# Decoder block on eight cores: three early tiles in the down projection, four split blocks per up slab, and the bf16 copy of f on GpSimd

## What was changed

It makes three edits.

- The down projection begins with the first 16 blocks of three tiles (`DN_EARLY` = 3) where it began with two. Tile 2's product is thereby cut in two like those of tiles 0 and 1, and six slabs, D0 to D5, are of the `dna` kind (six of eight blocks split), where four were.
- In the up slabs four of eight blocks are split, where five were.
- The bf16 copy of f moves from DVE to POOL. DVE made it one pair of tiles later, between its other work; POOL makes it right behind the product, and ahead of the low part.

```diff
-DN_FIRST = 16
+DN_FIRST, DN_EARLY = 16, 3
...
     plan("dna", 0, 1, DN_FIRST)
     plan("ln2s", 0, 1)
-    plan("dna", 1, 1, DN_FIRST)
+    for i in range(1, DN_EARLY):
+        plan("dna", i, 1, DN_FIRST)
     for t in range(KT):
-        plan("dn", t, t >= 2, FT if t >= 2 else FT - DN_FIRST)
+        plan("dn", t, t >= DN_EARLY, FT if t >= DN_EARLY else FT - DN_FIRST)
...
-MIX = {"cq": 6, "q": 6, "og": 8, "ga": 8, "gb": 8, "up": 5, "dna": 6, "dn": 8}
+MIX = {"cq": 6, "q": 6, "og": 8, "ga": 8, "gb": 8, "up": 4, "dna": 6, "dn": 8}
...
-                    first, last = (0, DN_FIRST) if name == "dna" else (DN_FIRST if n < 2 else 0, FT)
-                    mm = own(tile("dna", n) if n < 2 else t, slice(0, OWN), [f_sb[:, k, :] for k in range(FT)],
+                    first, last = (0, DN_FIRST) if name == "dna" else (DN_FIRST if n < DN_EARLY else 0, FT)
+                    mm = own(tile("dna", n) if n < DN_EARLY else t, slice(0, OWN), [f_sb[:, k, :] for k in range(FT)],
...
                 nc.gpsimd.tensor_tensor(f_sb[:, i, :], conv_v[i % 2][:, :], conv_g[i % 2][:, :], ALU.mult).then_inc(sm["f_ok"], 1)
+                po.wait_ge(sm["f_ok"], i + 1)
+                nc.gpsimd.tensor_copy(f_b[:, i, :], f_sb[:, i, :]).then_inc(sm["f_bf"], 1)
                 f_low(i)
...
-                    if n % 2 == 0 and 4 <= n <= 2 * FT + 2:
-
-                        i = n // 2 - 2
-                        ve.wait_ge(sm["f_ok"], i + 1)
-                        V.tensor_copy(f_b[:, i, :], f_sb[:, i, :]).then_inc(sm["f_bf"], 1)
```

More of the change, by code:

```diff
@@ L1169, in _ @@
                 elif name == "dn":
-                    t = tile("dna", n) if n < 2 else t
+                    t = tile("dna", n) if n < DN_EARLY else t
                     if n >= 2:
-                        ac.wait_ge(*free(tile("dna" if n < 4 else "dn", n - 2)))
+                        ac.wait_ge(*free(tile("dna" if n - 2 < DN_EARLY else "dn", n - 2)))
                     second(t, y_part[n % 2][:, :], OWN)
@@ L1604, in own_blocks @@
             got = cols(w_down, at)
-            got = got[:DN_FIRST] if name == "dna" else got[DN_FIRST if n < 2 else 0:]
+            got = got[:DN_FIRST] if name == "dna" else got[DN_FIRST if n < DN_EARLY else 0:]
         elif name == "up":
```

## The computation

```python
u = h @ w_up[l]                       # 1024 -> 2 * 2816
u = conv3(u) + conv_b[l]              # causal, depthwise, three taps
u_gate, u_val = u[..., :D_FF], u[..., D_FF:]
f = (jax.nn.silu(u_gate) * u_val) @ w_down[l]   # 2816 -> 1024
h = _layernorm(DN_ALPHA * h + f, ln2_g[l], ln2_b[l])
```

## Baseline

| | |
|---|---|
| time, median of 3 runs | 500.49 us (499.56 to 500.61) |
| the profiled execution's own time | 500.64 us |
| its span, slowest core (core 1) | 499.0 us |
| spans of the eight cores | 491.2 to 499.0 us |
| PE, PEld busy | 455.2 us (91%), 427.9 us (86%) |
| DVE, ACT, POOL busy | 318.1 us (64%), 257.8 us (52%), 34.1 us (7%) |
| moved by DMA | 87.89 MB, mean 176 GB/s |

### Profiler output for the unedited kernel

One profiled execution on the slowest core, in us unless ns is written; L12 is line 12 of the kernel. 1 busy time (PEld: TensorE's weight loads), 2 busy tenths in 40 slices (PEclk: granted clock), 3 DMA queues, 4 the chain that ended last, 5 costly groups with the idle time before them and its releaser, 6 DMA issues.

```text
span 499.0 us, 10834 instructions; the slowest of 8 cores (491.2 to 499.0 us)
## 1 busy us (share of the span) xinstructions
PE 455.2 (91%) x3654; PEld 427.9 (86%) x3654; DVE 318.1 (64%) x563; ACT 257.8 (52%) x509; POOL 34.1 (7%) x50
## 2 busy tenths in 40 slices
PE   1999999979899999999999999999399999977982
PEld 1888588869899999998999999999399999966982
DVE  2358679768444665353688787232569999988832
ACT  3346799247244544365624533101468888876613
POOL 0000100000000000000000000000003333440000
PEclk9999999999899999999999999999889999995995
DMA  7981101292855566534220205599459999889301
GB/s 197 276 298 44 49 36 43 71 292 103 248 200 186 171 221 215 197 98 150 93 85 1 85 3 167 190 314 343 167 160 305 331 322 322 284 274 305 152 1 42
DMA packets 26004, 87.89 MB, mean 176 GB/s; under 512 B 2736, under 2 KB 4912, under 8 KB 25952
## 3 DMA queue, kind: packets, MB, share of 16 engines
q1 hardware_dynamic: 23856, 85.21, 52.3%
q10 hardware_dynamic: 2096, 2.00, 1.5%
HBM read 86.67 MB, written 0.52 MB: 175 GB/s over the span
## 4 chain that ended last, share of the span: by engine, by line
PE 70%; DVE 11%; DMA 7%; ACT 5%; issue 5%; DVEq 0%; SPq 0%; ACTq 0%
PE psum_all L741 13%; PE psum_all L643 12%; PE psum_all L645 12%; PE psum_all L644 12%; PE psum_all L738 11%; PE psum_all L745 5%; DMA raw<-w_own 3%; DMA raw_r<-w_own 3%; DVE s_max L1424 2%; DVE psum_all L1347 1%; ACT conv_v L1188 1%; PE psum_all L914 1%; DVE conv_g L1527 1%; DMA raw<-xT 1%; DVE mix_lo_own L1319 1%
## 5 line engine op out<-in xcount | busy, mean ns | idle before, releaser
L643 PE MATMUL psum_all<-x_hi,ws_hi 128*128 128x512 f32 x112 | 44.7, 399 | 10.5 <-DVE ws_lo L1226 10.5
L644 PE MATMUL psum_all<-x_hi,ws_lo 128*128 128x512 f32 x112 | 44.3, 395 | 0.0
L645 PE MATMUL psum_all<-x_lo,ws_hi 128*128 128x512 f32 x112 | 44.2, 395 | 0.0
L1209 POOL TENSOR_TENSOR f_sb<-conv_v,conv_g 128x128 f32<-128x128 f32 x22 | 18.3, 830 | 344.0 <-ACT conv_g L1179 342.8
L643 PE MATMUL psum_all<-att_hi,ws_hi 128*128 128x260 f32 x128 | 37.5, 293 | 2.2 <-DVE q_rope L1399 2.2
L644 PE MATMUL psum_all<-att_hi,ws_lo 128*128 128x260 f32 x128 | 36.9, 288 | 0.0
L645 PE MATMUL psum_all<-att_lo,ws_hi 128*128 128x260 f32 x128 | 36.8, 288 | 0.0
L643 PEld LDWEIGHTS psum_all<-x_hi,ws_hi 128*128 128x128 f32 x112 | 21.5, 192 | 16.0 <-issue 11.6
L738 PE MATMUL psum_all<-parts,mix_hi_own 128*128 128x260 f32 x219 | 34.5, 293 | 0.6 <-DVE mix_lo_own L1319 0.2
L1319 DVE TENSOR_TENSOR mix_lo_own<-raw,mix_hi_own 128x1024 bf16<-128x1024 f32 (+2 forms) x29 | 29.7, 1029 | 2.0 <-ACT mix_hi_own L950 1.3
L738 PEld LDWEIGHTS psum_all<-parts,mix_hi_own 128*128 128x128 f32 x219 | 28.5, 188 | 1.8 <-issue 1.7
(11 more groups left out here) (280 smaller groups left out, 1277.0 us busy)
## 6 DMA issues: line engine op xcount, KB each, us to landing
raw<-w_own SPq DMA_DIRECT2D x88, 512.0 KB, 5.2
raw_r<-w_own SPq DMA_DIRECT2D x46, 512.0 KB, 6.5
raw<-xT SPq DMA_DIRECT2D x8, 512.0 KB, 7.8
raw<-w_win SPq DMA_DIRECT2D x7, 512.0 KB, 5.4
raw<-x_tok SPq DMA_DIRECT2D x7, 512.0 KB, 3.6
raw_parts<-w_own SPq DMA_DIRECT2D x5, 512.0 KB, 4.4
own_x<-xT ACTq DMA_DIRECT2D x1, 520.0 KB, 16.0
pos_i<-pos ACTq DMA_DIRECT2D x1, 512.0 KB, 11.6
```

Source lines behind the costliest of these rows:

```text
L643: pe.matmul(ps_out, w_h, m_h, start=start, stop=False)
L644: pe.matmul(ps_out, w_l, m_h, start=False, stop=False)
L645: return pe.matmul(ps_out, w_h, m_l, start=False, stop=stop)
L1209: nc.gpsimd.tensor_tensor(f_sb[:, i, :], conv_v[i % 2][:, :], conv_g[i % 2][:, :], ALU.mult).then_inc(sm["f_ok"], 1)
```

## Measured

New time over old: 0.9924, so faster.

The changed kernel takes 497.09 us, median of 5 runs (496.26 up), against 500.61 us for the kernel before in the same comparison: a ratio of 0.9924, with a 95% interval of 0.9905 to 0.9944. It is faster by 3.5 us by the medians, 3.8 us by the ratio, where 6.2 us were forecast.

The account below looks back on a forecast made before the run. An ACT-DVE ring was taken to bound the up stage; the down stage's start lost 11.8 us to waits and slow clock. 11.8 - 0.2 - 3.8 - 2.6 = 5.2, plus 1.0: 500.5 - 6.2 = 494.3 us, range 488 to 498.8.

Parts of the forecast that it names:

- Up stage: Up projection: PE sets the pace with four split blocks; 1.0 us gained, between 1.9 us and nothing.
- The ring: Up stage: ACT and DVE waiting on each other's splits set the pace; falls from 3.48 to 3.25 us a pair.
- POOL's copy: Up stage: copy of f taken as 540 ns, bounded by 455 to 1368; delays DVE by 0.1 us a pair.
- The wait for f: Start of the down stage: PE's wait of 2.88 us for the low part of f's last block goes.
- The step that failed: End of the up stage: most of ACT's and DVE's 5.4 us backlog goes, and with it small down-stage waits.
- The new wait at the sum: First sum, behind the second down tile: PE waits 3.8 us for D11's transfer and two splits; 2.5 to 5.7.
- The clock: Down stage: half clock behind the new wait at the sum costs 2.6 us, the middle of 4.0 and 1.1.
- The sum: Whole kernel: 5.2 us gained in the down stage and 1.0 us in the up stage, 6.2 us together.
- POOL in front of DVE: Rival, up stage: the copy holds up DVE's subtraction by 0.46 us a pair; 504 us, slower; chance 0.09.
- It doesn't do what it says: Rival, up stage: DVE's copy was no link, and a 0.2 to 0.25 us delay eats the smaller split; 500.5 us; 0.08.
- The wait only moves: Rival: D11 lands after 7.8 us, full price of the clock, no gain in the up stage; 498.6 us; chance 0.13.
- The look-ahead holds: Rival, down stage: D11 lands in 4.6 us, wait 2.5 us or below, clock not lowered; 487 to 491 us; 0.20.

Follow-up runs that it names:

- copy_dve: The changed kernel with the bf16 copy of f back on DVE; the two runs kept took 495.8 and 496.1 us.
- up5: The changed kernel with five split blocks in the up slabs again; the two runs kept took 499.6 and 500.0 us, ratio 0.9884.
- sum_late: The changed kernel with sums 0 and 1 taken behind down tile 3 and sums 2 to 5 one tile later; 492.37 us, ratio 0.9802.
- evict_sum: evict_first with the same later sums as sum_late; 492.54 us, ratio 0.9800.
- dna4: The changed kernel with four of eight blocks split in the dna slabs instead of six; 498.59 us, ratio 0.9921.
- evict_first: The changed kernel with ACT and DVE taking down tiles 0 to 2 out before splitting the slabs due at that step; 495.96 us, ratio 0.9869.

## Looking back

### Why the prediction was right in its sign and off in its size

- **Up stage.** Forecast 1.0 us, measured 1.07, in part by luck. The ring, where nothing else enters, fell to the predicted 3.25 us, and PE sets the pace. The charge of 0.1 us a pair for POOL's copy wasn't needed (without it 1.9 us were forecast), and a tile takes PE 1.66 us, not 1.646, which is 35 x 0.014 = 0.5 us. That leaves 1.4 us. The rest fits with the first tiles, which PE runs at half clock (0.50) for 2.9 to 6.2 us, depending on the core: the longer that is, the smaller the gain. Core 1 has 4.1 and 4.2 us of it before and after and gains 1.25 us (76.31 to 75.06); core 0 has 5.9 and 6.1 us and gains 0.8 us (76.79 to 75.98). No run varies this by itself.
- **POOL's copy.** The bounds of 455 to 1368 ns missed: it takes 290 ns. The two rows that bounded it have two inputs in SBUF, the copy one. Nothing hung on it, as copy_dve shows. Where it begins ahead of DVE's subtraction and runs on into it, it does cost DVE something: 0.05 us in the two subtractions of 0.73 us, out of 44 on core 0. The Trainium skill's rule that the prediction weighed ("SBUF — State Buffer", section "Who interferes with whom"), by which the one that is issued first holds the shared port for its whole length, would have DVE wait until the copy ends, 0.18 to 0.19 us in these two cases. The trace agrees in the direction, not in the length.
- **The wait for f.** Gone on all eight cores, as forecast.
- **The step that failed:** "with the ring no slower than PE most of that is gone, so this wait of 2.88 us goes, and with it the small waits ahead of it". The ring is slower than PE for the last three pairs, as the slabs split there have six blocks. 3.4 of 5.4 us of backlog are left, and DVE is behind when the down stage begins: from 446.22 to 451.99 us it splits without a pause. So PE waits 0.96 us for D5. The last six blocks of tile 0 take it another 1.46 us (447.70 to 449.16 us) where 6 x 0.1825 = 1.10 were reckoned, and it comes to the first sum 13.3 us after the last up tile (450.53 - 437.23), not 11.4.
- **The new wait at the sum.** Forecast 3.8 us, measured 3.85 on core 0 and 3.2 to 4.3 on all; place and releaser are as written. But the size is right by luck, as a difference of two numbers that are each 1.9 us off. The residual comes 17.15 us after the last up tile, not 15.3: D11 is issued at 6.4 us as forecast (6.2), lands 7.0 us later instead of 5.9, and D10's split ends on DVE only at 451.99 us, just when ACT is through with D11. And the chain that was forecast, D11's transfer and then its two splits, holds on cores 0, 2 and 6 alone. On the other five DVE never waits for D11: there the residual is late because DVE begins its row of six splits late, 8.3 to 10.6 us after the last up tile. That is the failed step once more.
- **The clock.** Forecast 2.6 us; 2.5 us by the windows of core 0, 2.41 in the mean.
- **The sum.** In the means 3.00 us were gained in the down stage where 5.2 were forecast. The residual comes 16.7 us after the last up tile, 1.4 us later than forecast, and the clock cost 0.2 us less. The other 1.0 us was never there to gain: what the prediction took as the state before was core 1, with 47.76 us the second longest down stage of the eight, and the mean is 46.74. That is 5.2 - 1.4 + 0.2 - 1.0 = 3.0 us.
- **The rivals.** "POOL in front of DVE" didn't come: with the copy on POOL the up stage is 0.2 us longer (copy_dve), not 5.4 us. "It doesn't do what it says" had half of it right: DVE's copy was no link of the ring (up5), but no delay ate the smaller split. "The wait only moves" came in part: the landing on core 0 is near its 7.8 us, but the wait is 3.85 us and not 5.7, the clock costs 2.5 us and not 4.0, and the up stage did gain. "The look-ahead holds" didn't come; a clock that isn't lowered is reached only with the sums moved, at 492.4 and 492.5 us (sum_late, evict_sum). dna4 shows that the failed step alone doesn't explain the size: with D5's wait gone, the transfers are late instead and the sum takes it back. Either DVE's row of splits or the transfers come last, so mending the one uncovers the other.

### What to carry to other kernels

A wait that is removed on an engine in order uncovers the next one, so ask what that engine asks for next, and whether anybody needs it there: moving a cheap side result (a sum for a later norm) some microseconds down its queue was worth 5.6 us of the two stages on top of the change, more than its three edits together (4.1 us). When an early stage is made faster, look at its last steps separately: the work done ahead there belongs to the next stage and has other sizes, and a pace read from the middle of the stage doesn't hold for it. Read each end of a wait for itself, since a difference can be right while both ends are late.

### What the runs showed of the hardware that was not expected

A wait of the same length costs a half clock on one core and nothing on another. In evict_first, the 5.00 us behind the first sum, on core 2 after a wait of 2.21 us and on core 1 after one of 2.20 us:

```profile
446.48:451.48 5.00, 4.84 (x48) 4.52 (x49) 4.34 (x7) 3.18 (x4) 0.00 (x0) 1.00 1.02 374
```

```profile
449.75:454.75 5.00, 5.00 (x27) 4.72 (x28) 3.88 (x7) 2.62 (x4) 0.00 (x0) 0.50 1.09 323
```

PE issues 48 matmuls in the one and 27 in the other, and down is 40.45 and 42.83 us. What decides between them these runs don't show; with no such wait (sum_late, evict_sum) no core fell below 1.00 in the down stage. And on POOL the cast keeps within 289 to 292 ns over 22 times, beside products that range from 455 to 963 ns. That need not be for its one input: wherever the cast and a subtraction of DVE overlap on core 0, 14 times, the cast began first, while 20 of the 22 products began with a subtraction running.
